# Half of the transposes of P in chunked attention: from TensorE to a transposing DMA issued by ScalarE

## The diff under test

P of odd steps (second head of each two) is no longer transposed by TensorE: ScalarE waits for its own exp and issues a transposing DMA from `P[:, 1]` into `PT[:, 1]` or `PT[:, 2]`, and pv of an odd step waits for that DMA. P of even steps is still transposed by TensorE and copied by VectorE, but T stands one step behind its scores and not two. `P` has two buffers where it had three, `PT` three where it had two. The exp of a step waits until the P of two steps before has been transposed, by a DMA (odd) or by TensorE (even).

```diff
@@ heads_items
-        if 2 <= i < n + 2:
-            o.append(("T", t, i - 2))
+        if 1 <= i < n + 1 and i % 2:
+            o.append(("T", t, i - 1))
         if 3 <= i < n + 3:
             o.append(("pv", t, i - 3))
...
+def buffer_of(i):
+    return 1 + i // 2 % 2 if i % 2 else 0
+
+def before_by(n, t, i):
+    return (t, i - n) if i >= n else (t - 1, 64 + i - n)
...
-        self.P = sb("P", [128, 3, 640], BF16, at=at)
-        self.PT = sb("PT", [128, 2, 640], BF16, at=at + 3840)
+        self.P = sb("P", [128, 2, 640], BF16, at=at)
+        self.PT = sb("PT", [128, 3, 640], BF16, at=at + 2560)
...
+        self.PT_in = [c("PT_in%d" % i, 16) for i in range(2)]
...
@@ values (TensorE)
-            w.wait_ge(self.PT_done, (t, i))
+            if i % 2:
+                w.wait_ge(self.PT_in[i // 2 % 2], (t, i))
+            else:
+                w.wait_ge(self.PT_done, (t, i))
...
@@ exp (ScalarE)
-            if i >= 3:
-                w.wait_ge(mm, ("T", t, i - 3))
+            before = before_by(2, t, i)
+            if before[0] and i % 2:
+                w.wait_ge(self.PT_in[before[1] // 2 % 2], before)
+            elif before[0]:
+                w.wait_ge(mm, ("T",) + before)
             w.wait_ge(self.z_done, (t, i))
...
+            if i % 2:
+                before = before_by(4, t, i)
+                if before[0]:
+                    w.wait_ge(mm, ("pv",) + before)
+                w.wait_ge(self.exp_done, (t, i))
+                e.dma_start_transpose(out=self.PT[:, buffer_of(i), :].rearrange("p (a b) -> p a b", b=128), in_=self.P[:, 1, :]).then_inc(
+                    self.PT_in[i // 2 % 2].sem, self.PT_in[i // 2 % 2].add((t, i)))
...
@@ copy_pT (VectorE)
-            e.tensor_copy(out=self.PT[:, i % 2, :], in_=self.psb(bank[item])[:, 0:640])...
+            e.tensor_copy(out=self.PT[:, 0, :], in_=self.psb(bank[item])[:, 0:640])...
```

More of the change, by code:

```diff
@@ L800, in turn_p @@
             for j in range(5):
-                ins = e.transpose(out=self.psb(bank)[:, j * 128:(j + 1) * 128], in_=self.P[:, i % 3, j * 128:(j + 1) * 128], identity=self.ident[:])
+                ins = e.transpose(out=self.psb(bank)[:, j * 128:(j + 1) * 128], in_=self.P[:, i % 2, j * 128:(j + 1) * 128], identity=self.ident[:])
             ins.then_inc(mm.sem, mm.add(item))
@@ L815, in values @@
                 rhs = self.V[:, (t - 1) % 2 if kb < NB else t % 2, kb % NB, h * 64:(h + 1) * 64]
-                ins = e.matmul(ps[:, PV1[0], c0:c0 + 64], lhsT=self.PT[:, i % 2, j * 128:(j + 1) * 128], rhs=rhs, start=(j == 0), stop=(j == 4))
+                ins = e.matmul(ps[:, PV1[0], c0:c0 + 64], lhsT=self.PT[:, buffer_of(i), j * 128:(j + 1) * 128], rhs=rhs, start=(j == 0), stop=(j == 4))
             ins.then_inc(mm.sem, mm.add(item))
@@ L968, in exp @@
             h, qb = step_of(i)
-            if i >= 3:
-                w.wait_ge(mm, ("T", t, i - 3))
+            before = before_by(2, t, i)
[3 more added lines that the diff above has]
+                w.wait_ge(mm, ("T",) + before)
             w.wait_ge(self.z_done, (t, i))
-            e.activation(out=self.P[:, i % 3, :], in_=self.z[:, i % 2, :], func=AF.Exp, bias=self.st(96 + i % 3), scale=-1.0,
+            e.activation(out=self.P[:, i % 2, :], in_=self.z[:, i % 2, :], func=AF.Exp, bias=self.st(96 + i % 3), scale=-1.0,
                          accum_out=self.st(104 + 8 * (h // 2 % 2) + 2 * qb + h % 2)).then_inc(self.exp_done.sem, self.exp_done.add((t, i)))
+            if i % 2:
[5 more added lines that the diff above has]
+                    self.PT_in[i // 2 % 2].sem, self.PT_in[i // 2 % 2].add((t, i)))
         def ctx(item):
@@ L1198, in copy_pT @@
                 w.wait_ge(mm, ("pv", t, i - 2))
-            e.tensor_copy(out=self.PT[:, i % 2, :], in_=self.psb(bank[item])[:, 0:640]).then_inc(self.PT_done.sem, self.PT_done.add((t, i)))
+            e.tensor_copy(out=self.PT[:, 0, :], in_=self.psb(bank[item])[:, 0:640]).then_inc(self.PT_done.sem, self.PT_done.add((t, i)))
         def norm(item):
```

## The computation

```python
scores = jnp.einsum("bqhd,bkhd->bhqk", qc, kb).astype(jnp.float32) + bias[None]
scores = jnp.where(valid[None, None, None, :], scores, NEG_INF)
p = jax.nn.softmax(scores, axis=-1).astype(vb.dtype)
return jnp.einsum("bhqk,bkhd->bqhd", p, vb)
```

## The kernel as it stood

| | |
|---|---|
| time, median of 3 (lowest to highest) | 2246.75 us (2243.97 to 2346.17) |
| profiled execution: time, span | 2244.42 us, 2242.6 us |
| spans of the 8 cores | 2232.1 to 2242.6 us |
| mean granted TensorE clock of the cores | 0.934 to 0.938 |
| busy: TensorE, VectorE, ScalarE, GpSimd | 89%, 43%, 38%, 8% of the span |
| shares of the chain of waits: TensorE, DMA, VectorE, ScalarE | 79%, 8%, 6%, 5% |
| moved by DMA | 348 MB, 155 GB/s on average |

### Its profile

The page is one execution under the profiler, slowest core; times in us unless marked ns, Lnnn a source line. Parts: engine busy times, 40 slices in busy tenths (PEclk is TensorE's granted clock), DMA queues, the critical chain, the costliest instruction groups (busy, mean ns, idle before and its releaser), DMA issues.

```text
span 2242.6 us, 30033 instructions; the slowest of 8 cores (2232.1 to 2242.6 us)
## 1 busy us (share of the span) xinstructions
PE 2002.8 (89%) x11936; PEld 990.3 (44%) x11936; DVE 970.1 (43%) x1884; ACT 841.9 (38%) x1611; POOL 175.6 (8%) x394
## 2 busy tenths in 40 slices
PE   2899999999899999989979898888988889997698
PEld 0444444444344444434434444444444444554243
DVE  0365556423233232205644436644366444765232
ACT  2444455222223222343533435434354343443311
POOL 2001112001011010110100100001000010000100
PEclk9899999999999999998989899989999889998699
DMA  9966769738979688588672644327443274334441
GB/s 195 171 162 151 174 148 190 174 74 162 190 203 180 140 160 172 165 170 192 146 158 90 227 152 148 127 80 249 154 142 118 98 249 151 118 102 160 150 146 71
DMA packets 69940, 348.13 MB, mean 155 GB/s; under 512 B 8772, under 2 KB 8774, under 8 KB 49224
## 3 DMA queue, kind: packets, MB, share of 16 engines
q1 hardware_dynamic: 59336, 269.65, 36.5%
q0 software_dynamic: 10464, 76.55, 24.3%
HBM read 367.67 MB, written 80.74 MB: 200 GB/s over the span
## 4 chain that ended last, share of the span: by engine, by line
PE 79%; DMA 8%; DVE 6%; ACT 5%; issue 2%; POOL 1%; SPq 0%; another core or an unknown queue 0%; DVEq 0%; ACTq 0%; POOLq 0%
PE ps L710 42%; PE ps L744 21%; DMA x<-wunits 4%; PE ps L765 3%; PE ps L789 3%; PE ps L801 3%; ACT hT L906 2%; PE ps L664 2%; DMA bias<-bias_t 2%; PE ps L703 2%; DMA slot<-wunits 2%; DVE PT L1199 1%; PE ps L816 1%; DVE z L1191 1%; ACT P L972 1%
## 5 line engine op out<-in xcount | busy, mean ns | idle before, releaser
L710 PE MATMUL ps<-hT,slot 128*128 128x512 bf16 x4704 | 1078.9, 386 | 8.7 <-ACT hT L906 7.0
L710 PEld LDWEIGHTS ps<-hT,slot 128*128 128x128 bf16 x4704 | 451.6, 99 | 556.5 <-issue 46.9
L744 PE MATMUL ps<-slot,act 128*128 128x512 bf16 x1904 | 444.6, 389 | 3.0 <-DVE act L1105 3.0
L972 ACT ACTIVATE P<-z,stats 128x640 bf16<-128x640 f32 x256 | 211.7, 827 | 387.1 <-DVE stats L1191 350.7
L744 PEld LDWEIGHTS ps<-slot,act 128*128 128x128 bf16 x1904 | 183.2, 100 | 222.1 <-issue 26.0
L1191 DVE CUSTOM_DVE_ANT_0 z<-ps,bias 128x640 f32<-128x640 f32 x256 | 208.9, 817 | 108.4 <-PE ps L789 68.6
L1112 DVE SCALAR_TENSOR_TENSOR th<-th,ps 128x512 f32<-128x512 f32 x198 | 135.6, 685 | 239.3 <-ACT th L953 239.3
L1160 DVE TENSOR_TENSOR tres<-ps,G 128x512 f32<-128x512 f32 x144 | 99.6, 692 | 314.6 <-ACT junk L943 274.0
L953 ACT ACTIVATE th<-ps 128x512 f32<-128x512 f32 x198 | 117.4, 593 | 302.4 <-PE ps L710 302.0
L1199 DVE COPY PT<-ps 128x640 bf16<-128x640 bf16 x256 | 124.6, 487 | 165.1 <-PE ps L801 165.1
L801 PE MATMUL ps<-ident,P 128*128 128x128 bf16 x1280 | 121.8, 230 | 66.6 <-DVE PT L1199 36.2
(11 more groups left out here) (79 smaller groups left out, 1219.9 us busy)
## 6 DMA issues: line engine op xcount, KB each, us to landing
slot<-wbf SPq DMA_DIRECT2D x111, 1024.0 KB, 7.3
x<-x SPq DMA_DIRECT2D x141, 512.0 KB, 4.9
slot<-wunits POOLq DMA_DIRECT2D x29, 1024.0 KB, 23.2
wbf<-wunits POOLq DMA_DIRECT2D x23, 1024.0 KB, 23.3
bias<-bias_t SPq DMA_DIRECT2D x64, 320.0 KB, 4.6
wbf<-slot SPq DMA_DIRECT2D x15, 1024.0 KB, 43.4
x<-xa SPq DMA_DIRECT2D x28, 512.0 KB, 9.5
x<-wunits POOLq DMA_DIRECT2D x24, 512.0 KB, 12.3
```

Of the source, the lines that this page charges most:

```text
L710: ins = e.matmul(ps[:, bank, :], lhsT=W[:, kc, c0:c0 + 128], rhs=self.hT[:, kc, :], start=(kc == 0), stop=(kc == KC - 1))
L744: ins = e.matmul(ps[:, bank, :], lhsT=lhsT, rhs=W[:, j - j0, :], start=(j == 0), stop=(j == last - 1))
L972: e.activation(out=self.P[:, i % 3, :], in_=self.z[:, i % 2, :], func=AF.Exp, bias=self.st(96 + i % 3), scale=-1.0, accum_out=self.st(104 ...
```

## Forecast, written ahead of the run

It took TensorE to bound the four attention stretches beside a feed-forward layer (busy 149 of 170 us). Its terms, 34 + 11 - 20 = 25 us saved, gave 2222 us, between 2165 and 2380 us.

## Timing with the edit

The edit cost 5.6% of the run time.

The changed kernel takes 2372.52 us (median of 4 runs, 2366.16 to 2374.9) against 2245.43 us: a ratio of 1.0564, 95% interval 1.0536 to 1.0592, slower by about 127 us. The profiled execution took 2366.16 us, its span is 2364.4 us; the cores' spans are 2335.9 to 2364.4 us, their mean granted TensorE clock 0.910 to 0.915. In some runs of any kernel, one of the four of the kernel before among them, the cores of one die or both show a lower granted clock and take longer, and ratios and the times of the experiments leave such runs out.

The account below looks back on a forecast made before the run.

Parts of the forecast that it names:

- The work taken away: Attention stretches: half of P's transposes leave TensorE, about 34 us, and half of P.T's copies leave VectorE, 11 us.
- 66.6 us of idle time before the transposes: TensorE's idle time, over half for the copy freeing the only bank; taken as mostly the same gain, not added.
- ScalarE's issue: ScalarE issuing 128 transposing DMAs: 1 to 1.5 us each, hidden in long steps; short steps lose some 20 us in all.
- Landing in 3 to 5 us: Each 160 KB transposing DMA lands in 3 to 5 us, taken from a plain 320 KB load's 4.6 us.
- the room by one pair of steps (4.3 us): Where steps are short, an odd step's values matmul stands 4.3 us after its exp begins, so issue does not hide.
- The way to the other side: Transposing DMA takes some 8 us, stretching each of 128 pairs about 2 us, near 2480 us; slower by over 2%: 0.35.

## Looking back

### Why the prediction was wrong

It forecast 2222 us, 25 us faster, and the kernel took 2372.5 us against 2245.4 us. The range (2165 to 2380 us) held the time only by its width; the direction was wrong. The main cause of the loss is that the transposing DMAs land late when bulk transfers use the DMA engines at the same time, and that both the reader of a transfer and the next writer of P wait for it in order. In the changed kernel without ten weight casts (transfers from DRAM to DRAM that GpSimd issues just ahead of and in the first attention stretch), with the transposes issued but unread, it took 2212.7 us; with the two waits put back 2301.2 us, 88 us more; with the casts put back as well some 2366 us (1.0564 times the 2239.4 us of the kernel before on that chip), of which the casts alone, by the kernel before without them, explain 12 us and the late landings beside them about 52 us.

Point by point:

- **The work taken away: 45 us (34 on TensorE, 11 on VectorE).** Right in kind, too small. With the odd transposes left out and nothing put in their place the kernel took 2177.5 us, 62 us less than the kernel before. By the pages of the two, TensorE's busy time fell by 50 us (2002.8 to 1953.2 us) and its idle time by 17 us. The 34 us were half of the transposes' share of the chain of waits; half of their busy time of 121.8 us would have been 61 us. Part of the 66.6 us of idle time before the transposes, which the prediction had set aside as the same gain seen again, went too.
- **ScalarE's issue: 1 to 1.5 us, hidden where the steps are long, and 20 us lost where they are short.** The duration was right, 1.20 us. Issue and traffic together, with transfers that nobody reads, cost 35 to 48 us over the kernel without them.
- **Landing in 3 to 5 us.** This is the step that failed. The median was 3.6 us, inside the guess, but a median does not set the time of an in-order pipeline: 12 of 128 landings took over 8 us and the worst of that core 39.4 us, and a late one stops both TensorE and ScalarE. The guess came from the median of the 320 KB bias loads, 4.6 us; the longest of the same 64 loads, issued beside the casts, took 42.4 us, and VectorE waited for it. The prediction had judged the room by one pair of steps (4.3 us) and the traffic by a window of the second stretch (33% busy). The first of the four attention stretches was 63% busy, and the GpSimd transfers in it had packets that held an engine for 2.0 us each in the window that was read; this stretch alone lost 63 of the 105 us that the four lost on the median core. The views that would have told, all of the kernel before, are the DMA share of each of the four stretches, who else has packets in flight there, and the longest landing beside the median.
- **The end of a stretch was not thought of.** The last odd step has no large matmul left behind which to land, and other transfers fill the DMA engines just then (91% for SyncE's queue from 1302 to 1318 us of the changed kernel). TensorE's waits for the DMA before the values matmul (L830) at the end of the second stretch, between 1604 and 1622 us (total us, times, longest):

```profile
PE ps L830 <- DMA PT<-P: 12.0, 2, 10.1
```

  The longest wait at the end of each of the four stretches was 12.1, 10.1, 10.3 and 6.9 us on this core, together about 39 us of the 108 us that TensorE waited for transposing DMAs.
- **The clock.** Also missing: during the long waits the granted clock fell (0.58 in a window where it had been 0.87), so eight large matmuls after a wait took 3.44 us in place of 1.90 us. Over the whole run the cores' clock was 0.910 to 0.915, before 0.934 to 0.938. The same TensorE work was busy 1953.2 us in the kernel without odd transposes and 1981.5 us in the changed one, 28 us more; the larger part of the loss is idle time.
- **The way to the other side (8 us to issue and land every time, near 2480 us)** named the right mechanism, a transfer too late for its reader, but as a slow mean and not as a tail. What came was a good median and a long tail, at half that loss.

What stays open: how the 35 to 48 us of issue and traffic divide between ScalarE's queue, the DMA engines and the clock, and whether later values matmuls or a second odd P buffer would hide the landings; neither was tried.

### What to carry to other kernels

A DMA put into a short in-order loop must be priced by its latest landings beside the traffic of that very stretch, not by its median or by its size: look at the DMA share stretch by stretch, at whose packets are in flight, and at the longest landing of a transfer that is there already. Full DMA engines cost by what is waited for: the same ten weight casts cost the kernel before 12 us, where VectorE waited for late bias loads, and the changed kernel some 65 us. Before such a change, run it with nobody reading the transfer and then with each wait alone: the differences price the issue, the traffic and the waiting.

### What the runs showed of the hardware

- A transposing DMA of 128x640 bfloat16 holds ScalarE's queue for 1.20 us and lands 2.6 us after the start of its issue at best; it is cut into 672 packets of 244 bytes on average. The Trainium skill, "Advanced Engine Details and Errata", section "X-Bar Transpose (TRN2)", calls transposing DMAs as fast as regular ones. In the median this run agrees: 3.6 us for these 160 KB, 4.7 us for plain loads of 320 KB. Beside bulk transfers the landings spread from 2.6 to 39.4 us on one core and up to 54.7 us on another.
- Such a tail is not the transposing DMA's alone: beside the same GpSimd casts in the kernel before, the longest plain 320 KB load took 41.0 to 43.1 us on the eight cores, against a median of 4.6 us on the slowest; with the casts left out, 11.1 to 13.5 us.
- With the ten GpSimd casts gone from the changed kernel, the worst landings of the cores were 12.9 to 15.5 us, and 8 to 14 of the 128 on each core still took over 8 us.
